# A new order for the last projections before the late attention, and one token buffer more

**Profile.** The page is one execution under the profiler, slowest core; times in us unless marked ns, Lnnn a source line. Parts: engine busy times, 40 slices in busy tenths (PEclk is TensorE's granted clock), DMA queues, the critical chain, the costliest instruction groups (busy, mean ns, idle before and its releaser), DMA issues.

```text
span 1113.9 us, 15250 instructions
## 1 busy us (share of the span) xinstructions
PE 1053.3 (95%) x5118; PEld 875.6 (79%) x5118; DVE 624.5 (56%) x1415; ACT 564.5 (51%) x1154; POOL 446.0 (40%) x215
## 2 busy tenths in 40 slices
PE   6999889899999999999999999999999889788898
PEld 4888778799888878888888888778887778667677
DVE  4545656888835467544545455442235978486742
ACT  5443657777734344444444444443244363878831
POOL 1444552233324444444444444414444244444333
PEclk9999999999999999999999999999999989898999
DMA  5364432111013332222223233243253122344113
GB/s 196 96 174 130 136 132 91 49 35 50 31 39 133 114 112 95 95 94 94 94 94 102 96 103 132 95 135 112 98 186 104 57 79 95 106 107 125 39 48 113
DMA packets 40604, 111.87 MB, mean 100 GB/s; under 512 B 7219, under 2 KB 10419, under 8 KB 39859
## 3 DMA queue, kind: packets, MB, share of 16 engines
q1 hardware_dynamic: 29724, 91.80, 25.2%
q10 hardware_dynamic: 10824, 19.35, 5.6%
HBM read 100.25 MB, written 7.96 MB: 97 GB/s over the span
## 4 chain that ended last, share of the span: by engine, by line
issue 44%; PE 25%; POOL 15%; DVE 9%; ACT 4%; DMA 2%; POOLq 1%; ACTq 0%; DVEq 0%
POOL WLO L634 13%; PE PS L1808 6%; PE PS L1810 6%; PE PS L1809 6%; PE PS L1990 2%; DVE PB L1318 2%; PE PS L2013 1%; ACT PB L875 1%; POOL PB L670 1%; PE PS L1949 1%; PE PS L1950 1%; DMA X<-xT 1%; PE PS L2152 1%; ACT WHI L692 1%; DVE BLO L1233 1%
## 5 line engine op out<-in xcount | busy, mean ns | idle before, releaser
L634 POOL TENSOR_TENSOR WLO<-RAW,WHI 128x1024 fp32r<-128x1024 f32 x155 | 376.7, 2431 | 543.2 <-ACT WHI L692 543.0
L692 ACT ACTIVATE WHI<-RAW 128x1024 fp32r<-128x1024 f32 x162 | 171.2, 1058 | 295.1 <-PE PS L1810 260.4
L1808 PE MATMUL PS<-HHI,WHI 128*128 128x512 f32 x648 | 257.0, 397 | 12.4 <-DVE HLO L1211 8.8
L1810 PE MATMUL PS<-HHI,WLO 128*128 128x512 f32 x648 | 254.4, 393 | 0.0
L1809 PE MATMUL PS<-HLO,WHI 128*128 128x512 f32 x648 | 254.2, 392 | 0.0
L1808 PEld LDWEIGHTS PS<-HHI,WHI 128*128 128x128 f32 x648 | 123.1, 190 | 40.4 <-issue 11.3
L1808 PE MATMUL PS<-BHI,WHI 128*128 128x512 f32 x368 | 145.3, 395 | 3.1 <-POOL WLO L634 1.8
L1810 PEld LDWEIGHTS PS<-HHI,WLO 128*128 128x128 f32 x648 | 122.8, 189 | 26.3
L1810 PE MATMUL PS<-BHI,WLO 128*128 128x512 f32 x368 | 143.4, 390 | 0.0
L1809 PE MATMUL PS<-BLO,WHI 128*128 128x512 f32 x368 | 143.3, 389 | 0.0
L1809 PEld LDWEIGHTS PS<-HLO,WHI 128*128 128x128 f32 x648 | 123.1, 190 | 25.6 <-issue 0.5
(11 more groups left out here) (306 smaller groups left out, 1670.7 us busy)
## 6 DMA issues: line engine op xcount, KB each, us to landing
RAW<-wstream SPq DMA_DIRECT2D x162, 512.0 KB, 3.2
X<-xT ACTq DMA_DIRECT2D x4, 512.0 KB, 9.3
bias_b<-bias_rows ACTq DMA_DIRECT2D x2, 1024.0 KB
FX<-bias_b ACTq DMA_DIRECT2D x8, 256.0 KB, 2.8
X<-xT ACTq DMA_DIRECT2D x8, 256.0 KB, 3.7
x_keep<-X ACTq DMA_DIRECT2D x2, 1024.0 KB, 6.0
X<-x_keep ACTq DMA_DIRECT2D x2, 1024.0 KB, 6.5
outT<-X ACTq DMA_DIRECT2D x8, 256.0 KB, 2.5
```

Of the source, the lines that this page charges most:

```text
L634: pool.tensor_tensor(WLO[:, s, :], RAW[:, s, :], WHI[:, s, :].bitcast(F), ALU.subtract).then_inc(split_lo, 1)
L692: act.activation(WHI[:, c % 2, :], RAW[:, c % 2, :], ACT.Copy).then_inc(split_hi, 1)
L1808: pe.matmul(dst, a[0], b[0], start=first, stop=False, **kw)
L1810: return pe.matmul(dst, a[1], b[0], start=False, stop=last, **kw)
```

**Starting point.**

| what | value |
|---|---|
| time, median of 3 runs (lowest to highest) | 1115.78 us (1110.96 to 1117.23) |
| time of the profiled execution, and its span | 1115.73 us, 1113.9 us |
| busy over the span: TensorE, VectorE, ScalarE, GpSimd | 95%, 56%, 51%, 40% |
| TensorE busy and granted clock, 880 to 900 us | 14.64 of 20 us, 0.80 |
| TensorE busy and granted clock, 900 to 920 us | 19.45 of 20 us, 0.94 |
| TensorE busy and granted clock, 940 to 960 us | 20.00 of 20 us, 1.00 |
| TensorE busy and granted clock, 960 to 980 us | 13.75 of 20 us, 0.83 |
| last matmul of m3 starts; first matmul of z7, of z0, of z1 | 888.25, 899.83, 908.13, 914.39 us |
| one unit of 512 columns (24 matmuls), z0 | 908.13 to 913.7 us |
| m1's last matmul, u5's first | 871.45 us, 873.27 us (1.43 us idle, released by GpSimd's WLO) |
| key part uk6 from its first matmul to z7's | 897.10 to 899.83 us |
| exponentials of maps 0, 1 and 2 start; map 2's end | 962.57, 966.36, 971.19; 973.6 us |
| copies of the values (LV), and of the next two weight units, on ScalarE | 2.1 us, 2.02 us |

**Reference program.**

```python
h = rms_norm(x, norm_g)
cq, ckv, kr, dq, dk, dv, mq, z = split(h @ w_in)     # widths 256 128 32 256 256 256 256 1024
# latent attention: 8 heads of 96 (64 + 32 rotated)
q = rope(rms_norm(rms_norm(cq, g) @ w_uq, qn_g))
k_nope, v = split(rms_norm(ckv, g) @ w_ukv)
k = rope(rms_norm([k_nope, kr], kn_g))
y_mla = softmax(q @ k.T * scale + causal) @ v
# differential attention: 4 heads, two score maps each
lam = exp(sum(lv[0] * lv[1])) - exp(sum(lv[2] * lv[3])) + lam_init
y_diff = rms_norm((softmax(s0) - lam * softmax(s1)) @ dv) * (1 - lam_init)
# memory attention: 4 heads on 256 memory tokens
y_mem = softmax(rms_norm(mq) @ k_mem.T / 8) @ v_mem
y = [y_mla, y_diff, y_mem] * silu(z)
x = x + y @ w_out
```

**Patch.** One head's tokens (the plain head 5, the memory queries) get a fifth buffer, X[:, 4:8], so that they are copied out of PSUM as soon as m3 is done. Units m2 and u5 change places, and z7 and uk6 too; z0 is multiplied ahead of head_turn(4). The scores of late map 0 are put before unit z5, which moves from PSUM bank 0 to 3, and those of map 1 behind the value part; VectorE's biased pass of map 0 comes before z5's scaling. ScalarE takes the Silu of the gates in three groups, copies the values behind map 0's exponentials, and copies the units wout2 and wout2+1 behind map 2's exponentials; GpSimd makes their low halves between the weights of map 1 and those of map 2. The sums, the exponential and the difference for lambda move to later places.

```diff
--- before.py
+++ after.py
@@ -59,7 +59,7 @@
     UNIT[_n] = NU
     NU += _c
 NPOS, NU = NU, NU - 2
-TAIL_UNITS = "c0 c1 c2 c3 d0 d1 d2 u4 d3 m0 m1 u5 m2 m3 uk6 z7 z0 z1 z2 uk7 z4 z3 z6 z5 ukv".split()
+TAIL_UNITS = "c0 c1 c2 c3 d0 d1 d2 u4 d3 m0 m1 m2 u5 m3 z7 uk6 z0 z1 z2 uk7 z4 z3 z6 z5 ukv".split()
 STORED = "c0 c1 c2 c3 d0 d1 d2 d3 m0 m1 m2 m3 z0 z1 z2 z3 z4 z5 z6 z7 u4 u5 ukv".split()
 ZS = [_u for _u in TAIL_UNITS if _u[0] == "z"]
 
@@ -434,7 +434,7 @@
             late("qn", [0, 1, 2, 3], False, 4, 1),
             plain([(0, 8, 32), (256, 8, 32)], [(128 * j, 128) for j in range(4)], [DQ, DQ + 1, DK, DK + 1], rope=(0, 16, 32, 0)),
             late("qn", [4, 5, 6, 7], False, 4, 1),
-            plain([(256, 4, 64)], [(256, 128), (384, 128)], [MQ, MQ + 1], v=(0, 256, DV), gain=[MQ_GAIN, MQ_GAIN]),
+            plain([(256, 4, 64)], [(256, 128), (384, 128)], [MQ, MQ + 1], tb=4, v=(0, 256, DV), gain=[MQ_GAIN, MQ_GAIN]),
             late("kn", LK[0:4], True, 2, 2),
             late("kn", LK[4:8], True, 2, 0)]
         SQUARES_OF = [n for n, h in enumerate(HEADS) if not h["mla"]]
@@ -450,7 +450,8 @@
                 return PS[:, h["bank"] + tk // 2, 256 * (tk % 2):256 * (tk % 2) + 256]
             return PS[:, h["bank"] + tk, 0:384]
 
-        TOKENS = [TOK] + [a_.rearrange("p a b -> p (a b)") for a_ in (FX[:, 4:7, :], X[:, 0:3, :])] + [PB[:, 2560:3584]]
+        TOKENS = [TOK] + [a_.rearrange("p a b -> p (a b)") for a_ in (FX[:, 4:7, :], X[:, 0:3, :])] + [PB[:, 2560:3584]] \
+            + [X[:, 4:8, :].rearrange("p a b -> p (a b)")]
 
         def token_free(k):
             return max([n + 1 for n in range(k) if HEADS[n]["tb"] == HEADS[k]["tb"]], default=0)
@@ -659,8 +660,10 @@
                 widest("ab", ab[i], wide)
             low_halves(at, UNIT["mem"])
             pool.wait_ge(split_lo, UNIT["down2"] + 1)
-            low_halves(UNIT["down2"] + 1, UNIT["wout2"] + 2)
+            low_halves(UNIT["down2"] + 1, UNIT["wout2"])
             for m in LATE:
+                if m["i"] == 2:
+                    low_halves(UNIT["wout2"], UNIT["wout2"] + 2)
                 if "latent" in m:
                     widest("late", m, wide_last)
                 elif m.get("mode") == "hold":
@@ -878,6 +881,15 @@
                             ins = act.activation(stat(m, SINK), stat(m, NMAX), ACT.Exp,
                                                  bias=row("sinks", 8)[:, m["h"]:m["h"] + 1])
                         ins.then_inc(A["exped"], 1)
+                        if name == "late" and i == -1:
+                            act.wait_ge(lam_sum, 1)
+                            act.activation(LAM[:, 2:4], LAM[:, 0:2], ACT.Exp).then_inc(lam_exp, 1)
+                            used(tail("ukv"))
+                            for tk in range(NT):
+                                act.activation(whole(LV[tk]), PS[:, (4, 5, 6, 7)[tk], :], ACT.Copy).then_inc(vm_hi, 1)
+                        if name == "late" and i == 1:
+                            stream(UNIT["wout2"])
+                            stream(UNIT["wout2"] + 1)
                         if name == "late" and i in (mla[4]["i"], mla[6]["i"]):
                             act.wait_ge(A["scores"], maps[i]["g0"])
                             o = 4 if i == mla[4]["i"] else 0
@@ -991,6 +1003,8 @@
                 h, tok = HEADS[k], TOKENS[HEADS[k]["tb"]]
                 if token_free(k):
                     act.wait_ge(h_tr, token_free(k))
+                if h["tb"] == 4:
+                    act.wait_ge(x_out, 32)
                 for tk in range(h["nt"]):
                     ins = act.activation(tok[:, tk * h["n"]:(tk + 1) * h["n"]], PS[:, h["bank"] + tk, 0:h["n"]], ACT.Copy,
                                          scale=RT[:, h["rt"] + tk:h["rt"] + tk + 1])
@@ -1101,36 +1115,39 @@
             head_hi(1)
             stream(UNIT["tail"] + 8)
             stream(UNIT["tail"] + 9)
+            def silu(names):
+                for z in names:
+                    act.wait_ge(scaled, SCALED["z"] + 1 + ZS.index(z))
+                    n = int(z[1])
+                    act.activation(FX[:, n, :], FX[:, n, :], ACT.Silu).then_inc(z_done, 1)
+
             used(tail("u4"))
             mla_squares(2)
-            stream(UNIT["tail"] + 10)
             head_root(2)
             used(tail("d3"))
             head_evac(3)
+            stream(UNIT["tail"] + 10)
             head_square(3)
+            stream(UNIT["tail"] + 11)
             head_root(3)
             head_hi(2)
-            stream(UNIT["tail"] + 11)
             stream(UNIT["tail"] + 12)
+            stream(UNIT["tail"] + 13)
             used(tail("u5"))
             mla_squares(4)
-            stream(UNIT["tail"] + 13)
-            head_root(4)
             stream(UNIT["tail"] + 14)
-            act.wait_ge(h_nrm, 4)
-            act.wait_ge(lam_sum, 1)
-            act.activation(LAM[:, 2:4], LAM[:, 0:2], ACT.Exp).then_inc(lam_exp, 1)
-            stream(UNIT["tail"] + 15)
             used(tail("m3"))
             head_evac(5)
+            head_root(4)
+            stream(UNIT["tail"] + 15)
+            head_square(5)
             head_hi(3)
             stream(UNIT["tail"] + 16)
-            head_square(5)
-            head_root(5)
-            head_hi(4)
             stream(UNIT["tail"] + 17)
             used(tail("uk6"))
             mla_squares(6)
+            head_root(5)
+            head_hi(4)
             stream(UNIT["tail"] + 18)
             head_root(6)
             stream(UNIT["tail"] + 19)
@@ -1141,18 +1158,13 @@
             stream(UNIT["tail"] + 21)
             head_hi(6)
             head_root(7)
+            silu(ZS[0:4])
             stream(UNIT["tail"] + 22)
             stream(UNIT["tail"] + 23)
+            silu(ZS[4:6])
             stream(UNIT["tail"] + 24)
             head_hi(7)
-            for z in range(8):
-                act.wait_ge(scaled, SCALED["z"] + 1 + ZS.index(f"z{z}"))
-                act.activation(FX[:, z, :], FX[:, z, :], ACT.Silu).then_inc(z_done, 1)
-            used(tail("ukv"))
-            for tk in range(NT):
-                act.activation(whole(LV[tk]), PS[:, (4, 5, 6, 7)[tk], :], ACT.Copy).then_inc(vm_hi, 1)
-            stream(UNIT["tail"] + 25)
-            stream(UNIT["wout2"] + 1)
+            silu(ZS[6:8])
             attention("late")
             u = UNIT["wout2"]
             with act.Fori(0, 3) as i:
@@ -1364,8 +1376,12 @@
                 for i in range(-1, len(maps) + (2 if name == "ab" else 3)):
 
                     steps = [(biased, i + 1), (normed, i)]
-                    for f, j in (steps[::-1] if name == "late" else steps):
-                        if 0 <= j < len(maps):
+                    if name == "late" and i == 1:
+                        dve.wait_ge(lam_exp, 1)
+                        link(dve.tensor_tensor(LAM[:, 0:1], LAM[:, 3:4], LAM[:, 2:3], ALU.subtract))
+                        link(dve.tensor_scalar(LAM[:, 0:1], LAM[:, 0:1], -LAM_INIT, None, ALU.add))
+                    for f, j in (steps[::-1] if name == "late" and i > 0 else steps):
+                        if 0 <= j < len(maps) and (name == "ab" or f is normed or j > 0):
                             f(A, maps[j])
                     if name == "ab" and i == LAST_CMP + 3:
                         dve.wait_ge(cmp_hi, 1)
@@ -1754,15 +1770,11 @@
             head_norm(3)
             head_lo(2)
             head_turned(3)
-            lv = row("lam", 128).rearrange("p (a b c) -> p a b c", a=2, b=2)
-            prod = GATE[:, :, :].rearrange("p a b -> p (a b)")[:, 24:88].rearrange("p (a c) -> p a c", a=2)
-            link(dve.tensor_tensor(prod, lv[:, :, 0, :], lv[:, :, 1, :], ALU.mult))
-            dve.tensor_reduce(LAM[:, 0:2], prod, AX.X, ALU.add).then_inc(lam_sum, 1)
             mla_norm(4)
             mla_turned(4)
             head_lo(3)
+            z_scale(7, 0)
             head_norm(5)
-            z_scale(7, 0)
             head_turned(5)
             head_lo(4)
             mla_norm(6)
@@ -1777,12 +1789,14 @@
             head_lo(6)
             z_scale(3, 0)
             z_scale(6, 3)
+            lv = row("lam", 128).rearrange("p (a b c) -> p a b c", a=2, b=2)
+            prod = GATE[:, :, :].rearrange("p a b -> p (a b)")[:, 24:88].rearrange("p (a c) -> p a c", a=2)
+            link(dve.tensor_tensor(prod, lv[:, :, 0, :], lv[:, :, 1, :], ALU.mult))
+            dve.tensor_reduce(LAM[:, 0:2], prod, AX.X, ALU.add).then_inc(lam_sum, 1)
             head_lo(7)
-            z_scale(5, 0)
-            dve.wait_ge(lam_exp, 1)
-            link(dve.tensor_tensor(LAM[:, 0:1], LAM[:, 3:4], LAM[:, 2:3], ALU.subtract))
-            link(dve.tensor_scalar(LAM[:, 0:1], LAM[:, 0:1], -LAM_INIT, None, ALU.add))
             dve.wait_ge(h_tr, 8)
+            biased(ATT["late"], LATE[0])
+            z_scale(5, 3)
             attention("late")
 
             def x_final(n):
@@ -2024,7 +2038,7 @@
             def attention(name):
```

(24 more changed lines are left out.)

**Forecast.** The prediction took TensorE to bound the kernel, idle only around head 3's turn and where late attention starts. 1115.8 + 2.4 us of lag (z1's gain included), less about a microsecond of slack, gave 1117 us, range 1110 to 1122.

**After the run.** Slower: a run takes 1.1% more time than it did.

The changed kernel took 1126.16 us (median of 7 runs, 1124.8 to 1130.47) against 1115.78 us before. The ratio is 1.0111, with a 95% interval of 1.0091 to 1.0131, so the change costs some 10 us by the medians and 12 us by the ratio (10 to 15 us by its interval). The profiled execution took 1125.16 us, with a span of 1123.4 us.

The account below looks back on a forecast made before the run.

Parts of the forecast that it names:

- likeliest case: Whole kernel: time within 0.5% of before, chance 0.75; faster by over 0.5% had 0.13, slower by over 0.5% 0.12.
- z7 fills the first wait and u5's gap goes: TensorE around head 3's turn: with the new buffer, z7 fills 2.79 us of wait for head 4's norm; u5's 1.43 us goes.
- z0 arrives some 3.3 us after uk6 is done: After head 3's turn: ScalarE copies z0 only behind head 3's high halves, so z0 arrives some 3.3 us after uk6.
- z1 ... 2.41 + 2.72 us: Right behind head 4's turn: z1 waits for high and low halves that free bank 6, 2.41 + 2.72 us.
- about 0.6 us is left of the gain: Start of z1, end of the first spot: 913.8 us against 914.39, so about 0.6 us of gain left.
- scores of map 2 start near 963.3 us, 3 us earlier: Start of late attention: map 0's exponentials come forward, shortening TensorE's 5.29 us wait for map 1's biased pass; 3 us earlier.
- GpSimd's two low halves ... stand ahead of map 2's weights: GpSimd in late attention: 4.66 us of low halves delay map 2's weights, ending about 980.6 us instead of 978.2.
- less about a microsecond for slack in the pipeline: Final sum: about a microsecond taken off 1115.8 + 2.4 us for slack, giving 1117 us.
- The strongest way to the slower side: Waits at z0, z1 and map 2 each leave TensorE at half clock some microseconds more; time 1123 us.

**Why the prediction was wrong.**

The prediction was 1117 us, 1110 to 1122, within 0.5% of before in its likeliest case. Measured were 1126.16 us against 1115.78, a ratio of 1.0111 (1.0091 to 1.0131), 4 us above the range. The cause of the outcome is three new orders, of which two cost about 7 us each (between 5 and 8 us, as medians, ratios, or differences from each run's own kernel before are taken), against a gain of some 6 us from the rest of the change in the stretch up to head 7's turn (119.7 us before, 113.8 with all three undone; one trace each):

1. Unit z0 ahead of head 4's turn. z0 no longer ran while the halves that z1 needs were written, so TensorE waited 5.25 us at z1 and then worked at half clock. With the turn alone put back in front, the changed kernel took 1118.73 us, 7.4 us less; with the other two also undone the same exchange took off 8.4 us (1118.57 to 1110.18).
2. The next two weight units split on GpSimd in front of map 2's weights. With ScalarE's copies, and so GpSimd's low halves, one map earlier, the changed kernel took 1119.17 us, 7.0 us less. This part alone, put into the kernel before, made it slower, 1119.21 us against 1114.53. GpSimd's order alone is not it: with the low halves behind map 2's weights and ScalarE's copies left late, the kernel took 1130.5 us.
3. Unit z5 behind map 0's scores: 1.9 us later start of map 2's scores in every trace that has it. What it is worth in the kernel's time was not resolved (1119.17 against 1118.57 us, intervals overlapping).

With all three undone, the kernel took 1110.18 us against 1113.76 before (0.9959, 0.9939 to 0.9979), so what is left of the change is a gain. In the trace the gain lies in the stretch with the new token buffer and the exchanges of m2 with u5 and of z7 with uk6; behind it, where the scores and the biased pass were moved forward, the stretches are within 0.8 us of the kernel before. No run took these parts one by one.

Step by step:

- "z7 fills the first wait and u5's gap goes": right. TensorE's 2.79 and 2.57 us of wait became one of 0.78 us, and the wait of 1.43 us at u5 is gone.
- "z0 arrives some 3.3 us after uk6 is done", "z1 ... 2.41 + 2.72 us": the second is right in size, the first 0.8 us too small (waits of 4.11 and 5.25 us). What failed is the sum behind it, "about 0.6 us is left of the gain". It counted both units at full clock. z0's and z1's first matmuls ran at half clock (0.63 us each instead of 0.39), so the two units took 7.16 and 6.94 us instead of some 5.6. Counted from a common matmul, z1 began 0.7 us later than before and not 0.6 us earlier, and head 7's turn came 1.6 us later, and 3.1 to 3.2 us later in three other traces with the same order. Head 4's turn placed ahead of z0 took 7.1 us off that stretch, and 9.1 us between the two runs with the other two orders undone. The prediction saw the exposed halves of head 4 and set them against the gain as if they made a draw.
- "scores of map 2 start near 963.3 us, 3 us earlier": wrong, and the step that failed outright: the wait was put down to VectorE alone, and the scores came 3.5 us later than before, counted from the common matmul. Map 1's biased pass, which the profile before named as the releaser, was in fact ready by 961 us in the changed kernel. Map 2 is the first map with stacked operands, and its scores also wait for 16 small transfers which SyncE may issue only after z5. They are 0.63 us apart: first at 955.44 us, sixteenth at 964.97, scores at 967.26. In the kernel before they went from 954.56 to 964.08 us, and the scores began at 966.47, so both releasers ended there within about 0.1 us (map 1's exponentials, which wait for the same biased pass, began at 966.36), and only one was named. With ScalarE's copies of the weight units moved out of the way in the kernel before, the biased pass came 1.9 us ahead of the scores, and the scores started only 0.1 us sooner after the first transfer (11.8 us instead of 11.9). The wait for the transfers stands in the code and was left out of the prediction. The change put z5 later, so the lead turned into 1.8 us of lag in this stretch, on top of the 1.6 us of the stretch ahead of it.
- "GpSimd's two low halves ... stand ahead of map 2's weights": right in mechanism and nearly in size. A lead of 3 us was to become a lag of 2.4, a step of 5.4 us; the stretch from map 2's scores to map 4's grew by 4.9 us. But the forecast started from a lead that didn't exist: ScalarE reached the two units at 973.8 us and not at 970.5, and counted from the common matmul map 2's weights were done 8.4 us later than before, where 2.4 us had been foreseen. The missing 6 us are the 3 us of lead and the 3.4 us of lag that stood in its place, less the half microsecond by which the step itself was smaller.
- "less about a microsecond for slack in the pipeline": there was none. The two stretches behind map 4's scores lost 2.7 and 1.1 us more, though the 1.1 us is no more than traces with the same code there differ by. After its wait of 3.89 us TensorE did map 4's scores in part at half clock (0.63 us for a matmul that takes 0.39), and the granted clock from 980 to 1000 us was 0.74 against 1.00 before.
- The strongest way to the slower side, half clock after the waits at z0, z1 and map 2, was what happened at all three places (granted clocks of 0.57, 0.58 and 0.50 right behind the waits). A time slower by over 0.5% had been given a chance of 0.12. Its 1123 us were still 3 us too low; they leave out the transfers, which put map 2's scores behind instead of ahead. How much of the 3 us these account for was not measured, as undoing z5's order alone showed no resolved gain. Behind the wait at map 2 the clock was at half before the change too (0.54 against 0.50 in the first 5 us), so that place added little.

**What to carry to other kernels.**

Before a piece of work is moved from behind a step to in front of it, ask what it had been covering: the gate unit z0 covered the writing of the halves that the next unit, z1, waits for, and one exchange was worth 7 us. A row names one releaser, that which came last; when work is advanced, list every other semaphore that the waiting instruction needs and find each one's time in the trace, queues of small transfers included. Here a wait of 5.29 us was put down to VectorE, and with VectorE's part 1.9 us earlier it was 5.20 us. Work for the next stage belongs in a wait of all engines that it uses (here 7 us of waiting for transfers), not in the first place behind it.

**What the runs showed of the hardware.**

- Sixteen small SBUF to SBUF transfers from SyncE's queue were issued 0.63 us apart, 9.5 us from first to last, and the last was usable 2.3 us after the start of its issue (964.97 to 967.26 us).
- A VectorE multiplication of four columns took 1.25 us beside GpSimd's subtraction of two 128x1024 tiles, and 0.16 us beside GpSimd's multiplications by a scalar (at 977.36 us in the profile before). In the profile before, a VectorE product of two 128x256 tiles took 2.45 us at 893.34 us, beside two such subtractions of GpSimd (890.40 us, 5.11 us), and the next product of this shape, at 896.69 us, took 0.42 us.
- Half clock is not always granted at the same place. The same code from the first memory scores on took 21.8 to 22.9 us in four traces and 25.1 to 25.2 us in four others, so a gain of 2 us ahead of it may be absent from a single profiled execution.
